# A decoder layer on eight cores: gates, one convolution branch and two output projections moved relative to the last attention iterations

## The chip, the cores and the metric

The kernel runs as one program on the 8 cores of a Trainium2 chip. Core c computes the output of the c-th block of 128 tokens and takes as input the 1024 tokens that end with that block, padded at the front. No core talks to another. The time is the device time of the slowest core in microseconds (us). Each core has TensorE (PE, with its weight loads PEld), VectorE (DVE), ScalarE (ACT), GpSimd (POOL) and SyncE (SP), each with its own queue of instructions in a fixed order, which meet through semaphores.

## The reference

One layer (DEPTH = 1, D_MODEL = 1024, SEQ = 1024) in float32, cut to what the change touches:

```python
def hybrid_mixer(h, ...):
    z = jnp.einsum("btd,de->bte", h, w_in)
    (a_b, a_c, a_u, q, k, v, f_logit, c_val, c_gate, g_a, g_b, g_c) = split_columns(z)
    y_a = a_b * causal_depthwise_conv(a_c * a_u, conv_a)                 # 3 taps
    y_a = jnp.einsum("btc,cd->btd", y_a, w_out_a)
    log_f = jax.nn.log_sigmoid(f_logit + b_forget)
    o = forgetting_attention(q, k, v, log_f)                             # 16 heads of 64
    y_b = jnp.einsum("btc,cd->btd", o, w_out_b)
    u = causal_depthwise_conv(c_val * sigmoid(c_gate), conv_c) + conv_c_bias   # 31 taps
    u = jax.nn.silu(layer_norm(u, ln_c_gain, ln_c_bias))
    y_c = jnp.einsum("btc,cd->btd", u, w_out_c)
    ga, gb, gc = jnp.split(jax.nn.sigmoid(concat([g_a, g_b, g_c]) + b_gate), 3, axis=-1)
    merged = ga * y_a + gb * y_b + gc * y_c
    return jnp.einsum("btd,de->bte", merged, w_o)
```

Around it stand RMS norms with residual sums, a cross-attention to 256 memory tokens, and a SwiGLU feed-forward part. In the attention, `log_f` is summed along the tokens (c) and c[query] - c[key] is added to the scores ahead of a causal softmax.

## The kernel before

**Weights as a stream of tiles.** All weight matrices are cut on the host into tiles of 128 x 1024 float32 (512 KB), stacked in `wt` in the order of use and numbered n = 0 to T_END. SP loads them in that order (`load_tile`, L282) into a ring of RAW = 5 slots (`w_raw`). Each tile is then split into a rounded part and a remainder: ScalarE writes `w_hi` (`split_hi`, L292), and VectorE or POOL writes `w_lo` (`split_lo`, L297). `by_pool(n)` says which of the two. The split tiles stand in a ring of SPLIT = 4. A raw slot is free again when its tile's `w_lo` is written; a split slot is free when TensorE has multiplied its tile. From tile T_RAW = 85 on the raw ring has nine slots (`raw_more`), and from T_SPLIT = 84 on the split ring has five; the added slots lie on memory that the attention uses, so the first load into them waits until it is over. In the queues of ScalarE, VectorE and POOL the splits stand between the other steps: `splits.before(n)` puts there all splits not yet issued whose slot was last held by a tile below n, each with its own waits.

**Three kinds of products.** Every product is three passes (hi x hi, hi x lo, lo x hi). A tile of keys or values works on all 1024 tokens (`column_products`, L319, 48 matmuls of 512 columns). A tile of queries or of a branch works on the core's own 128 tokens and a halo (`two_part_products`, L333 and L336). The gates and the output projections have eight tiles each, of six matmuls of 512 columns (`row_products`, L352, called from `own_gemm`, and from `half_gemm` for w_out_c).

**The attention loop.** Iteration e = 0 to 7 treats pair e of heads and prepares pair e + 1. TensorE runs: scores of head 0, queries of e + 1, scores of head 1 (L603, L605), keys of e + 1, transposes of the probabilities (L411), values of e + 1, the outputs of e (L616), transposes of the values, then branch e + 1: two tiles for c_val and c_gate (`branch_c`) and three for a_c, a_u and a_b (`branch_a`). The scores of head 0 wait for the sum of a_c, those of head 1 for that of a_b, since they share PSUM. Between them VectorE has the row maxima, the scaling of the probabilities, the 31 taps of convolution C in two sums `u_acc` and `u_odd` (L1188), the three taps of convolution A (`conv_a`), remainders (L421), and the steps of a branch: sums of two PSUM parts (L343), the sigmoid of c_gate after ScalarE's exp (L1217, L1219, L1221) and the product for `a_pad`. Iteration 7 has no next pair. Its place is taken by gate B (8 tiles, psum 0) under the softmax and gate C (8 tiles, psum 1) ahead of the outputs.

**The projections.** After the loop come w_out_b, the mean of the layer norm ahead of its last tile (`column_sums`, L670), gate A with the variance sum in it, w_out_a, and w_out_c, each of 8 tiles; the layer norm's steps on VectorE and ScalarE, the gate additions (L1199), the sigmoids and the merging multiplications lie beside these. Then w_o, the memory attention and the feed-forward part follow. The gate biases come as rows spread over the partitions into one buffer `row` (L477), each loaded by POOL once the gate before it was added.

**Decay rows.** The summed log gates are split into `c_st`, 16 rows of two parts in SBUF. POOL copies for each pair and head one row of it into the key tile and one into the query tile by small DMAs (L503, L505).

## Time and profile before

| | |
|---|---|
| time of 3 runs, median (lowest to highest) | 682.4 us (680.82 to 683.35) |
| profiled execution, span on the slowest core (core 0) | 679.2 us; its own time isn't listed beside it |
| spans of the cores | 670.1 to 679.2 us |
| PE / PEld busy | 611.9 us (90%) / 518.9 us (76%) |
| DVE / ACT / POOL busy | 536.4 us (79%) / 377.1 us (56%) / 211.5 us (31%) |
| DMA moved | 117.79 MB, mean 173 GB/s |
| chain that ended last | PE 53%, DVE 29%, DMA 8%, ACT 5%, issue 5% |
| `w_lo` on DVE / on POOL (L297, from `w_raw`) | 88 tiles, mean 1459 ns / 50 tiles, mean 2650 ns |

The span goes from the first to the last instruction of a core. The busy share is an average over stages with different limits, so each stage has to be read by itself. The stages of interest, in us from the span's start: the loop's iterations begin at about 83, 122, 167, 212, 257, 300, 345 and 390; the projections end at 501.4 with w_out_c.

### The profile page before, as it was taken

Reading aid. Unit: us, or ns where it says so; the run is one execution under the profiler, and the core shown is the slowest. Engines: PE = TensorE matmul, PEld = TensorE weight load, DVE = VectorE, ACT = ScalarE, POOL = GpSimd, SP = SyncE. Lnnn points to the kernel's source line nnn. Section 1 sums busy time; section 2 is a strip of 40 time slices with the busy share of each in tenths; the row PEclk is TensorE's granted clock in tenths of the full one; section 3 lists DMA queues with packets and bytes.
Section 4 is the critical chain, followed back from the end, with each engine's and each line's share of the span. In section 5 each row is a group of like instructions: output and inputs, shape, how many; then the busy total and the mean of one; then the engine's idle time right before and its main releaser. Section 6 shows DMA issues by size and latency. Waiting matters only on the chain.

```text
span 679.2 us, 8679 instructions; the slowest of 8 cores (670.1 to 679.2 us)
## 1 busy us (share of the span) xinstructions
PE 611.9 (90%) x3310; PEld 518.9 (76%) x3310; DVE 536.4 (79%) x743; ACT 377.1 (56%) x480; POOL 211.5 (31%) x124
## 2 busy tenths in 40 slices
PE   2999899999999999999999797687878998999995
PEld 1988789788897897888978785466656986777773
DVE  3727997958958969689587889789779756999986
ACT  5628654344534444545434464756485665877774
POOL 2224502203112021040120425535434322666652
PEclk9899899899998999989989989888979997999999
DMA  8812513315115143151241477995999954799991
GB/s 264 271 63 67 185 56 114 111 32 177 41 63 160 58 119 101 34 185 62 73 147 31 126 212 235 263 307 176 274 349 319 280 185 154 258 316 334 331 340 62
DMA packets 33529, 117.79 MB, mean 173 GB/s; under 512 B 4624, under 2 KB 4784, under 8 KB 33488
## 3 DMA queue, kind: packets, MB, share of 16 engines
q1 hardware_dynamic: 31104, 112.74, 52.2%
q0 software_dynamic: 2096, 3.83, 1.8%
q10 hardware_dynamic: 288, 0.68, 0.4%
q8 instruction: 26, 0.43, 0.3%
q14 instruction: 15, 0.12, 0.1%
HBM read 116.55 MB, written 0.52 MB: 172 GB/s over the span
## 4 chain that ended last, share of the span: by engine, by line
PE 53%; DVE 29%; DMA 8%; ACT 5%; issue 5%; SPq 0%; DVEq 0%; ACTq 0%
PE ps L319 26%; DVE w_lo L297 11%; PE ps L352 9%; DMA raw_more<-wt 6%; PE ps L336 5%; PE ps L411 4%; PE ps L616 3%; PE ps L333 3%; ACT w_hi L292 2%; DVE split_more L297 2%; DVE u_acc L1188 2%; DMA xin<-x 2%; PE ps L603 2%; DVE c_sig L1219 1%; DVE u_odd L1188 1%
## 5 line engine op out<-in xcount | busy, mean ns | idle before, releaser
L297 POOL TENSOR_TENSOR w_lo<-w_raw,w_hi 128x1024 fp32r<-128x1024 f32 x50 | 132.4, 2650 | 348.8 <-ACT w_hi L292 348.7
L319 PE MATMUL ps<-h_t,w_hi 128*128 128x512 f32 (+1 forms) x608 | 181.6, 385 | 0.0
L292 ACT ACTIVATE w_hi<-w_raw 128x1024 fp32r<-128x1024 f32 x138 | 142.7, 1053 | 34.0 <-PE ps L352 18.1
L297 DVE TENSOR_TENSOR w_lo<-w_raw,w_hi 128x1024 fp32r<-128x1024 f32 x88 | 127.7, 1459 | 19.1 <-ACT w_hi L292 18.7
L319 PEld LDWEIGHTS ps<-h_t,w_hi 128*128 128x128 f32 x608 | 113.1, 196 | 22.3 <-DVE h_t L421 0.3
L319 PE MATMUL ps<-h_t,w_lo 128*128 128x512 f32 (+1 forms) x304 | 115.4, 379 | 0.0
L336 PE MATMUL ps<-h_t,w_hi 128*128 128x256 f32 (+2 forms) x384 | 95.0, 321 | 1.4 <-DVE w_lo L297 0.9
L319 PEld LDWEIGHTS ps<-h_t,w_lo 128*128 128x128 f32 x304 | 59.4, 195 | 11.6
L333 PE MATMUL ps<-h_t,w_lo 128*128 128x128 f32 (+2 forms) x384 | 65.5, 252 | 0.0
L336 PEld LDWEIGHTS ps<-h_t,w_hi 128*128 128x128 f32 x384 | 60.2, 193 | 2.6 <-DVE w_lo L297 1.2
L333 PEld LDWEIGHTS ps<-h_t,w_lo 128*128 128x128 f32 x384 | 61.4, 190 | 0.0
L297 DVE TENSOR_TENSOR w_lo<-raw_more,w_hi 128x1024 fp32r<-128x1024 f32 x31 | 51.5, 1679 | 6.9 <-ACT w_hi L292 6.8
L292 ACT ACTIVATE w_hi<-raw_more 128x1024 fp32r<-128x1024 f32 x42 | 44.2, 1055 | 16.4 <-DMA raw_more<-wt 12.2
L1188 DVE SCALAR_TENSOR_TENSOR u_acc<-u_pad,par,u_acc 128x128 f32<-128x128 f32 x120 | 52.0, 434 | 0.0
L352 PE MATMUL ps<-w_hi,n_t 128*128 128x512 f32 x140 | 47.6, 403 | 3.0 <-DVE n_t L421 1.9
L950 ACT ACTIVATE prob<-ps,nmax 128x1024 f32<-128x1024 f32 x16 | 17.8, 1113 | 44.9 <-DVE nmax L1269 44.9
L1188 DVE SCALAR_TENSOR_TENSOR u_odd<-u_pad,par,u_odd 128x128 f32<-128x128 f32 x112 | 40.8, 364 | 0.0
L297 POOL TENSOR_TENSOR w_lo<-raw_more,w_hi 128x1024 fp32r<-128x1024 f32 x11 | 29.7, 2699 | 32.8 <-ACT w_hi L292 32.7
L421 DVE TENSOR_TENSOR o_t<-ps,o_t 64x128 fp32r<-64x128 f32 (+1 forms) x18 | 6.0, 333 | 41.6 <-ACT o_t L418 41.3
L352 PE MATMUL ps<-w_hi,h_t 128*128 128x512 f32 x92 | 32.9, 422 | 3.4 <-DVE w_lo L297 2.8
L352 PEld LDWEIGHTS ps<-w_hi,n_t 128*128 128x128 f32 x140 | 26.3, 188 | 10.8 <-DVE n_t L421 2.3
L603 PE MATMUL ps<-kh,qh 128*128 128x512 f32 x64 | 21.0, 456 | 14.1 <-DVE a_y L343 12.7
(226 smaller groups left out, 1104.4 us busy)
## 6 DMA issues: line engine op xcount, KB each, us to landing
w_raw<-wt SPq DMA_DIRECT2D x151, 512.0 KB, 5.1
raw_more<-wt SPq DMA_DIRECT2D x52, 512.0 KB, 8.4
xin<-x SPq DMA_DIRECT2D x8, 512.0 KB, 13.7
row<-rows POOLq DMA_DIRECT2D x5, 512.0 KB, 8.8
mem_in<-mem SPq DMA_DIRECT2D x2, 512.0 KB, 11.5
u_acc<-rows POOLq DMA_DIRECT2D x2, 512.0 KB, 8.2
row<-rows ACTq DMA_DIRECT2D x1, 512.0 KB, 7.2
res<-x SPq DMA_DIRECT2D x1, 512.0 KB, 15.0
```

What stands on the lines that cost most here:

```text
L292: act.activation(weights(n)[HI], raw(n), ACT.Copy).then_inc(w_hi_done, 1)
L297: eng.tensor_tensor(lo, raw(n), hi.bitcast(F32), ALU.subtract).then_inc(w_lo_p if by_pool(n) else w_lo_v, 1)
L319: last = pe.matmul(o, w[a][:, kd * P:(kd + 1) * P], moving(i, kd, b), start=(kd == 0 and a == b), stop=(kd == KD - 1 and a == LO))
L333: pe.matmul(out[:, 0:tokens], w[LO][:, block], moving(kd)[:, HI, :], start=False, stop=False)
L336: last = pe.matmul(both, w[HI][:, block], moving(kd), start=(kd == 0), stop=(kd == KD - 1))
L352: last = pe.matmul(o, stationary[a], w[b][:, c], start=(first and a == b), stop=(final and a == LO))
L411: last = pe.transpose(ps[:, c0 + k * P:c0 + (k + 1) * P], src[:, k * P:(k + 1) * P], ident[:, :])
L603: pe.matmul(o, qh[h][rows_used, plane, :], kh[h][rows_used, plane, i * HALF:(i + 1) * HALF], start=(plane == STACK), stop=(plane == ROWS a ...
L616: last = pe.matmul(psum[2][:, 0:2 * P], vh[:, a, j, :], pt[:, b, j, :], start=(j == 0 and a == b), stop=(j == TB - 1 and a == LO))
L950: act.activation(prob[:, h, :], psum[2 + h][:, :], ACT.Exp, bias=nmax[:, h:h + 1], accum_out=prob_sum[:, h:h + 1]).then_inc(e_ready, 1)
L1188: ins = v.scalar_tensor_tensor(acc, src, w, acc, ALU.mult, ALU.add)
L1219: v.reciprocal(c_sig[:, :], c_sig[:, :]).then_inc(sig_step, 1)
```

## The change

The order of use is no longer that of the stack: `TILE_AT` maps the n-th tile used to its place in `wt`. The order becomes: iteration 4 has gate B (psum 1) between `branch_c(5)` and `branch_a(5)`; iteration 5 has branch 6 and then branch 7; iteration 6 has no branch, and after it gates C (psum 3) and A (psum 1) run; then come both scores of pair 7, seven tiles of w_out_b with the sums of the layer norm among them, the transposes of pair 7's probabilities, w_out_a with pair 7's outputs in its middle, the last tile of w_out_b, and w_out_c. The numbers T_RAW and T_SPLIT, from which the rings are longer, become 105 and 108. POOL splits the odd tiles of gate B as well. The bias rows go directly into three gate buffers, two of them at the start. `c_st` now lies in the memory of `o_t`; POOL writes it to the DRAM tensor `c_rows` and loads the decay rows from there. `mem_in` and `res` are loaded after tile T_OA + 4 instead of T_OC + 4. ScalarE's and VectorE's queues follow the new order. Cut to its core:

```diff
+
...
+W_GB = W_PAIR + PER_PAIR * (PAIRS - 1)
...
+GATE_B_IN = PAIRS - 4
+
+T_K, T_V, T_F, T_Q, T_C, T_A = [use(0)], [use(1)], use(2), [use(3)], [use(4, 2)], [use(6, 3)]
+for e in range(PAIRS - 1):
+    w_pair = W_PAIR + PER_PAIR * e
+    T_Q.append(use(w_pair))
+    T_K.append(use(w_pair + 1))
+    T_V.append(use(w_pair + 2))
+    for b in BRANCHES[e]:
+        w_pair = W_PAIR + PER_PAIR * (b - 1)
+        T_C.append(use(w_pair + 3, 2))
+        if e == GATE_B_IN:
+            T_GB = use(W_GB, KD)
+        T_A.append(use(w_pair + 5, 3))
+T_GC, T_GA = use(W_GC, KD), use(W_GA, KD)
+T_OB, T_OA = use(W_OB, KD - 1), use(W_OA, KD)
+T_OB_LAST = use(W_OB + KD - 1)
+T_OC = use(W_OC, KD)
 T_O = T_OC + KD
 T_XQ = T_O + KD + 2
...
 B_MEM = TB
 B_X1, B_X2, B_OUT = B_MEM + MB, B_MEM + MB + 1, B_MEM + MB + 2
...
 
-    if n <= T_PAIR:
-        return n <= T_F or n in (T_C[0], T_A[0], T_PAIR)
+    if n <= T_Q[1]:
+        return n <= T_F or n in (T_C[0], T_A[0], T_Q[1])
+    if T_GB <= n < T_GB + KD or n >= T_GC and n < T_OC:
+        return n % 2 == 1
     if n < T_GC:
-        return n in T_V or n - 1 in T_A or n in (T_GB, T_GB + 2)
-    if n < T_OA:
-        return n % 2 == 1
-    return n % 3 == 1 and n != T_OC + 1
+        return n in T_V or n - 1 in T_A
+    return n % 3 == 1
 
...
         row_2 = u_flat
...
+        c_st = o_t[:, :, :, :].rearrange("p k s t -> p (k s t)")[0:NH, :].rearrange("p (s t) -> p s t", s=2)
+        c_rows = nc.dram_tensor("c_rows", (NH, 2, T), F32, kind="Internal").ap()
+        gate.append(row)
         mask_f = mean_sb
...
                     tiles += 1
             for n in range(tiles, T_END):
                 load_tile(sp, n)
-                if n == T_OC + 4:
...
+            for g, r in enumerate((R_GATE_B, R_GATE_C)):
+                load_row(r, gate[g][:, :], gate_in)
             pool.wait_ge(n_ready, TB)
-            load_row(R_GATE_B)
+            load_row(R_GATE_A, gate[2][:, :], gate_in)
...
+            pool.wait_ge(c_hi, 1)
+            pool.wait_ge(c_lo, 1)
+            pool.dma_start(c_rows, c_st.bitcast(F32)).then_inc(c_saved, 16)
             for e in range(PAIRS):
-                pool.wait_ge(*((s_ready, 2 * e) if e else (c_lo, 1)))
+                pool.wait_ge(*((s_ready, 2 * e) if e else (c_saved, 16)))
...
-                                   c_st[n:n + 1, :, :].bitcast(F32)).then_inc(rows_in, 16)
+                                   c_rows[n:n + 1, :, :]).then_inc(rows_in, 16)
...
-            splits.before(T_GC + 2)
-            pool.wait_ge(g_added, 1)
-            load_row(R_GATE_C)
-            splits.before(T_OB + 3)
-            pool.wait_ge(g_added, 2)
-            load_row(R_GATE_A)
-            splits.before(T_OA + 3)
-            pool.wait_ge(g_added, 3)
+            splits.before(T_OC - 2)
+            pool.wait_ge(m_done, 1)
             load_row(R_MEM)
...
+                if e == GATE_B_IN + 2:
+                    pe.wait_ge(g_added, 1)
...
+                    if e == PAIRS - 1:
+                        pe.wait_ge(*((ab_ready, e) if i else (au_summed, e)))
                     last_tokens(T_C[e] + i, o, NC_TOK)
...
+                if e == PAIRS - 1:
+                    pe.wait_ge(ac_ready, e)
...
-                    pe.wait_ge(ac_ready, e + 1)
+                    pe.wait_ge(ac_ready, min(PAIRS, e + 2) if e >= PAIRS - 2 else e + 1)
                 else:
-                    pe.wait_ge(ab_ready, e + 1)
+                    pe.wait_ge(ab_ready, min(PAIRS, e + 2) if e >= PAIRS - 2 else e + 1)
+                    if e == PAIRS - 1:
+                        pe.wait_ge(g_added, 2)
...
+                keys(e + 1)
                 for h in range(2):
                     prob_transposes(e, h)
-                if e + 1 < PAIRS:
-                    values(e + 1)
-                else:
-                    pe.wait_ge(v_lo, PAIRS)
-                    own_gemm(pe, T_GC, KD, psum[1], own)
+                values(e + 1)
                 outputs(e)
-                if e + 1 < PAIRS:
-                    value_transposes(e + 1)
-                    branch_c(e + 1)
-                    branch_a(e + 1)
+                value_transposes(e + 1)
...
+                for b in BRANCHES[e]:
+                    branch_c(b)
+                    if e == GATE_B_IN:
+                        pe.wait_ge(v_lo, e + 2)
+                        own_gemm(pe, T_GB, KD, psum[1], own)
+                    branch_a(b)
+            own_gemm(pe, T_GC, KD, psum[3], own)
+            pe.wait_ge(v_lo, PAIRS)
+            own_gemm(pe, T_GA, KD, psum[1], own)
...
+            last = PAIRS - 1
+            scores(last, 0)
+            scores(last, 1)
+            pe.wait_ge(conv_done, KD)
+            pe.wait_ge(g_added, 3)
+            column_sums(psum[1][:, 0:P], u_acc, mean_ps)
+            for k in range(KD - 1):
+                if k == 5:
                     pe.wait_ge(sq_ready, 1)
-                    column_sums(psum[3][:, HALF:HALF + P], u_sq, var_ps)
-            own_gemm(pe, T_GA, KD, psum[1], own, ready_ga)
-
-            def ready_a(k):
-                if k == 0:
-                    pe.wait_ge(y_lo, 1)
-            own_gemm(pe, T_OA, KD, psum[2], lambda k: block(y_t, k), ready_a)
+                    column_sums(psum[1][:, HALF:HALF + P], u_sq, var_ps)
+                out_b(k)
+            for h in range(2):
+                prob_transposes(last, h)
+            pe.wait_ge(y_lo, 1)
+            pe.wait_ge(mean_done, 1)
+            pe.wait_ge(root_done, 1)
+            for k in range(KD):
+                if k == KD // 2:
+                    outputs(last)
+                out_a(k)
+            out_b(KD - 1)
...
+                for b in BRANCHES[e]:
+                    gate_exp(b)
+
+
+            last = PAIRS - 1
+            splits.before(T_OB)
+            softmax_exp(last)
+            act.wait_ge(mean_ps, 1)
+            act.activation(mean_sb[:, :], psum[1][:, 0:P], ACT.Copy, scale=1.0 / D).then_inc(mean_done, 1)
+            splits.before(T_OB + 1)
+            act.wait_ge(gemm_done, T_GA + KD)
             act.wait_ge(y_ready, KD)
             rounded(act, y_t[:, :, HI, :], a_y[:, :, :], y_hi)
...
+            splits.before(T_OB + 3)
             load_table(ACT.Sqrt)
-            splits.before(T_OB + KD - 1)
             act.wait_ge(xc_ready, 1)
             act.activation(u_sq[:, :, :], u_acc[:, :, :], ACT.Square).then_inc(sq_ready, 1)
-            splits.before(T_GA + 2)
+            splits.before(T_OB + 5)
             act.wait_ge(var_ps, 1)
-            act.activation(rstd[:, :], psum[3][:, HALF:HALF + P], ACT.Sqrt, bias=eps[:, 0:1], scale=1.0 / D)\
+            act.activation(rstd[:, :], psum[1][:, HALF:HALF + P], ACT.Sqrt, bias=eps[:, 0:1], scale=1.0 / D)\
                .then_inc(root_done, 1)
...
+            splits.before(T_OA)
+            probs_hi(last)
+            splits.before(T_OA + 2)
             act.wait_ge(zl_ready, KD)
             act.activation(u_sq[:, :, :], u_acc[:, :, :], ACT.Sigmoid).then_inc(zs_ready, 1)
-            splits.before(T_OA + 2)
+            splits.before(T_OA + 4)
+            gate_sigmoid(2, 3)
+            outputs_hi(last)
+            splits.before(T_OA + 6)
             act.wait_ge(z_ready, 1)
             rounded(act, z_t[:, :, HI, :], u_acc[:, :, :], z_hi)
-            splits.before(T_OA + 4)
-            gate_sigmoid(0, 3)
+            splits.before(T_OB_LAST)
+            gate_sigmoid(0, 1)
+            splits.before(T_OC + 1)
+            gate_sigmoid(1, 2)
...
+            for e in range(PAIRS - 1):
...
+                conv_taps(e, range(KC))
+                conv_sum(e)
+                if e + 2 < PAIRS:
                     conv_a(e)
...
+                for b in BRANCHES[e]:
+                    splits.before(T_C[b])
+                    branch_c_val(b)
+                    splits.before(T_C[b] + 1)
+                    branch_c_gate(b)
+                    if e == GATE_B_IN:
+                        splits.before(T_GB + 2)
+                        branch_c_input(b)
+                        splits.before(T_GB + KD)
+                        gate_add(0, psum[1], T_GB + KD)
+                    branch_a_c(b)
+                    splits.before(T_A[b])
+                    if e != GATE_B_IN:
+                        branch_c_input(b)
+                    splits.before(T_A[b] + 1)
+                    branch_a_input(b)
+                    splits.before(T_A[b] + 2)
+                    branch_a_b(b)
+                    if e + 3 == PAIRS:
+                        conv_a(b)
+            last = PAIRS - 1
+            for k in range(KD):
+                splits.before(T_GC + k)
+                conv_taps(last, range(2 * k, 2 * k + 2))
+            splits.before(T_GA)
+            gate_add(1, psum[3], T_GC + KD)
+            for k in range(KD):
+                conv_taps(last, range(2 * KD + 2 * k, min(2 * KD + 2 * k + 2, KC)))
+                splits.before(T_GA + k)
+            conv_sum(last)
+            splits.before(T_GA + KD)
+            gate_add(2, psum[1], T_GA + KD)
+            softmax_max(last)
...
+            softmax_scale(last)
+            splits.before(T_OB + 1)
+            v.wait_ge(mean_done, 1)
+            v.tensor_tensor(u_acc[:, :, :], u_acc[:, :, :], all_tiles(mean_sb), ALU.subtract).then_inc(xc_ready, 1)
+            splits.before(T_OB + 3)
             v.wait_ge(y_hi, 1)
             remainder(v, y_t[:, :, LO, :], a_y[:, :, :], y_t[:, :, HI, :], y_lo)
...
+            splits.before(T_OB + 5)
             v.wait_ge(root_done, 1)
...
+            splits.before(T_OA)
+            probs_lo(last)
...
+            splits.before(T_OA + 4)
             v.wait_ge(zs_ready, 1)
             v.tensor_tensor(u_acc[:, :, :], u_acc[:, :, :], u_sq[:, :, :], ALU.mult).then_inc(z_ready, 1)
-            splits.before(T_OA + 2)
+            outputs_lo(last)
+            splits.before(T_OA + 6)
             v.wait_ge(z_hi, 1)
             remainder(v, z_t[:, :, LO, :], u_acc[:, :, :], z_t[:, :, HI, :], z_lo)
+            splits.before(T_OB_LAST)
+            v.wait_ge(gemm_done, T_OA + KD)
+            v.wait_ge(g_sig, 1)
+            v.tensor_tensor(merged[:, :], psum[1][:, :], gate[2][:, :], ALU.mult).then_inc(m_done, 1)
```

## Rows read from the trace of the kernel before

**Rows 1.** Stretches: busy us of PE, PEld, DVE, ACT, POOL; clock, DMA share, GB/s.

```profile
257.00:300.30 43.30, 41.79 (x250) 36.81 (x251) 34.90 (x68) 20.27 (x27) 7.19 (x6) 1.00 0.33 99
...
390.20:501.40 111.20, 91.02 (x369) 70.68 (x369) 93.61 (x98) 64.53 (x71) 49.95 (x21) 0.88 0.85 255
...
405.50:426.10 20.60, 17.18 (x89) 13.24 (x88) 20.50 (x24) 10.04 (x11) 12.16 (x6) 1.00 0.81 248
...
426.10:451.50 25.40, 16.42 (x59) 12.36 (x58) 21.29 (x25) 14.36 (x16) 12.67 (x6) 0.80 0.98 281
...
451.50:466.00 14.50, 14.50 (x73) 11.86 (x71) 11.81 (x8) 12.38 (x15) 8.81 (x4) 1.00 0.84 270
...
482.80:501.40 18.60, 14.31 (x53) 10.89 (x51) 11.98 (x11) 8.68 (x10) 6.36 (x3) 0.82 1.00 320
```

**Rows 2.** Chain of waits, 390 to 501.5: start, us, what.

```profile
392.40 4.95 PE ps L352 x12
...
408.79 0.26 DVE u_acc L1188
...
455.98 1.78 PE ps L670 x16
...
457.76 8.38 PE ps L352 x36
...
475.29 16.55 DMA raw_more<-wt
```

**Rows 3.** Timeline of POOL and PE at the start; landing of L503's loads.

```profile
67.43 0.55 POOL L503 DMA_DIRECT2D kh<-c_st  x1 [1.38 <-DVE c_st L421]
...
74.08 1.18 PE L603 MATMUL ps<-kh,qh 128*128 128x512 f32 x4 [1.39 <-DVE qh L1161]
...
DMA to landing us min/median/max: 1.8/2.5/3.9
```

**Rows 4.** Timeline of DVE and POOL at the branches.

```profile
80.81 0.33 DVE L1221 TENSOR_TENSOR u_pad<-u_pad,c_sig 128x160 f32<-128x160 f32 x1
...
339.76 1.15 DVE L1219 RECIPROCAL c_sig<-c_sig 128x160 f32<-128x160 f32 x1
...
340.29 2.38 POOL L297 TENSOR_TENSOR w_lo<-w_raw,w_hi 128x1024 fp32r<-128x1024 f32 x1 [4.78 <-ACT w_hi L292]
...
340.95 1.91 DVE L1221 TENSOR_TENSOR u_pad<-u_pad,c_sig 128x160 f32<-128x160 f32 x1
...
342.78 1.21 DVE L297 TENSOR_TENSOR w_lo<-w_raw,w_hi 128x1024 fp32r<-128x1024 f32 x1
```

**Rows 5.** Timeline of DVE and PE where an iteration ends.

```profile
340.59 1.11 PE L603 MATMUL ps<-kh,qh 128*128 128x512 f32 x4
...
343.91 0.42 DVE L343 TENSOR_REDUCE a_pad<-ps 128x130 f32<-128x260 f32 x1
...
344.57 0.42 DVE L343 TENSOR_REDUCE a_y<-ps 128x128 f32<-128x256 f32 x1
...
345.14 1.61 PE L603 MATMUL ps<-kh,qh 128*128 128x512 f32 x4 [1.51 <-DVE a_y L343]
...
374.83 1.04 PE L411 MATMUL ps<-ident,v_t 128*128 128x128 f32 x8
...
385.42 1.11 PE L603 MATMUL ps<-kh,qh 128*128 128x512 f32 x4
...
390.25 2.05 PE L603 MATMUL ps<-kh,qh 128*128 128x512 f32 x4 [3.65 <-DVE a_y L343]
```

**Rows 6.** Timeline of PE around gate C.

```profile
407.23 0.48 PE L352 MATMUL ps<-w_hi,h_t 128*128 128x512 f32 x1
...
423.24 3.03 PE L616 MATMUL ps<-pt,vh 128*128 128x256 f32 x24
```

**Rows 7.** Timeline of DVE: the layer norm's scales.

```profile
463.56 6.40 DVE L1351 TENSOR_SCALAR u_acc<-u_acc,par 128x128 f32<-128x128 f32 x8
```

**Rows 8.** DMA issues from 405.5 to 426.1: count, size, median us to landing.

```profile
w_raw<-wt SPq DMA_DIRECT2D x10, 512.0 KB, 6.1
```

More of the change, by code:

```diff
@@ L79 @@
 T_END = n
+use(len(TILE_AT), T_END - len(TILE_AT))
 C_CONVC = 0
@@ L942, in _, with softmax_exp @@
             gate_exp(0)
-            for e in range(PAIRS):
+            def softmax_exp(e):
                 for h in range(2):
-                    if e + 1 == PAIRS:
-                        splits.before(T_GB + 1 + h)
                     act.wait_ge(m_ready, 2 * e + h + 1)
@@ L971, in _ @@
                 for h in range(2):
                     rounded(act, o_t[head(h), e, HI, :], psum[2][head(h), head_cols(h)], o_hi)
[L973 to L980 removed]
+            for e in range(PAIRS - 1):
+                softmax_exp(e)
+                queries_hi(e + 1)
+                keys_hi(e + 1)
+                keys_copy(e + 1)
+                probs_hi(e)
+                values_out(e + 1)
+                outputs_hi(e)
+                values_hi(e + 1)
+                for b in BRANCHES[e]:
+                    gate_exp(b)
@@ L1265, in _, with softmax_max @@
             branch_c_input(0)
-            for e in range(PAIRS):
+            def softmax_max(e):
                 for h in range(2):
```

194 lines of the change are left out of this document (57 added, 137 removed).

## The prediction

> **What bounds the kernel now.** The table by stages comes first [rows 1]. In an attention iteration (257.0 to 300.3) TensorE is busy 41.8 of 43.3 us and the DMA share is 0.33: TensorE sets the pace and the transfers have room. In the stretch that ends with w_out_c (390.2 to 501.4, 111.2 us) it turns round: TensorE is busy 91.0 us at a mean granted clock of 0.88, VectorE 93.6 us, and the DMA share is 0.85. This stretch holds 48 row-product tiles (gates B and C, w_out_b, gate A, w_out_a, w_out_c). The chain of waits shows what one costs when nothing is late: 36 matmuls, six tiles, in 8.38 us, 1.40 us a tile [rows 2]; 48 of them are 67 us. The rest of the chain there holds a DMA of 16.55 us [rows 2] and VectorE steps. So the projections are held up by transfers and by VectorE, the loop is held up by TensorE, and the change moves work from the former into the latter.
>
> Times below are of one execution, whose slowest core spans 679.2 us; its own time isn't listed beside its span. The median of the runs is 682.4 us, so 3.2 us lie around the span, and I subtract from 682.4.
>
> **Start (+1 us).** The decay rows now go to a DRAM tensor before POOL reads them back. Before, POOL issues the first row load at 67.43, and four issues and 2.5 us of landing later the rows are there, about 72; the first scores start at 74.08, behind VectorE [rows 3]. The write adds its own landing. No row shows a write of 128 KB; the nearest, these small loads, land in 1.8 to 3.9 us [rows 3]. Taking 3 us, the rows arrive at about 75: +1 us (0 to +3). POOL's split for the next queries tile waits behind the reads too; its 2.4 us are within the upper bound.
> For such a transfer the Trainium skill (DMA: Bandwidth & Descriptors, "Anatomy of one DMA") has a fixed cost of about 2.0 us plus the bytes at 436 GB/s, an estimate of 2.3 us here, by which this term would be +0.3 us; no run here shows it.
> The two gate rows loaded early are issued behind POOL's third split, when the x blocks are in; I cost them at nothing (with that cover gone: 0.5 MB each at 248 GB/s [rows 1], 2 us each).
>
> **Gate B in iteration 4 (+14 us).** Eight tiles on TensorE are 8 x 1.40 = 11.2 us. Their first halves are split under the value product, but the later ones are not ahead. POOL takes four at 2.38 us, VectorE four at 1.21 [rows 4]: a pair takes 3.6 us where TensorE wants 2.8. That the two engines work in file and not side by side shows in one row: u_pad takes 1.91 us when POOL runs from 340.29 to 342.67, and 0.33 us when POOL is idle [rows 4]. Three pairs late by 0.8, plus the sigmoid steps (1.15 and 0.33 us [rows 4] and a short one) that VectorE has between the halves, give 4 us of waits. One gap goes: scores (h=1) waited 1.51 us for a_y [rows 5], because VectorE did the sigmoid steps last; now they lie under gate B, and about 0.5 us of it is left. 11.2 + 4 - 1 = 14 us. Below: no waits and no gap, 9.7. Above: the pace of gate C before, eight tiles from 407.2 to 423.2 [rows 6], 16 us, and 2 us of sigmoid steps, 18. DMA isn't the limit: its share is 0.33 here. New waits: the gate addition sits in VectorE's queue ahead of the a_c sum, so scores (h=0) of iteration 5 starts some 0.6 us late, counted above.
>
> **Branch 7 in iteration 5 (+3.5 us, and +1 us of clock).** Its five tiles run 9.5 us on TensorE (in iteration 6 from 375.9, the end of the value transposes, to the scores at 385.4 [rows 5]) and leave iteration 6, so they cost nothing in total. But they now wait for branch 6's PSUM halves to be summed: TensorE is done with branch 6 when it starts the scores at 340.6, VectorE sums a_pad at 343.9 and a_y at 344.6 [rows 5]. Before, scores (h=0) and the queries filled this. One POOL tile less lies in the way (V comes later), so the sum is at about 342.9: 2.3 us, then 1.2 us for a_y. Bounds 0 and 6. conv_a(6) and conv_a(7) (1.4 us each) run where TensorE has 11 us of keys. After gaps like these TensorE runs some microseconds at half clock (12 matmuls in 4.95 us, at the 1.2 GHz level, behind the 3.65 us gap [rows 2, 5]): +1 us.
>
> So the value transposes of pair 7, which end at 375.9 before, end at 375.9 + 1 + 14 + 9.5 + 3.5 + 1, about 405 us.
>
> **From there to the end of w_out_c (84 us, before 116).** Before it is 501.4 - 375.9 = 125.5 us, 9.5 of them the branch. TensorE's work after is 40 x 1.40 = 56 us, two scores of 1.11 [rows 5], two sums of 1.78 [rows 2], some 5 of transposes and outputs: 67 us. What it waits for, in three parts:
> - Gates C and A, 16 tiles: 29 us. Before, gates B and C went from 392.4 to 423.2, 30.8 us [rows 2, 6], also with the first tiles loaded ahead; less 1.7 us of probability transposes (405.5 to 407.2 [rows 1, 6]) and 2.2 us of half clock (4.95 for two tiles, not 2.8), plus 2 us for taps (31 instead of 20 beside them).
> - From the last gate tile to the first of w_out_c: 39 us. ScalarE's queue rules: split of the last tile, gate addition, two maxima, exp (7 us), mean, four splits or roundings at 1.05, table, square: 14 us; sums and two tiles 4.6; transposes 1.7; rounding and remainder of the probabilities 3.4; the layer norm's eight steps 3 to 6.4 [rows 7]; sigmoid, product, two splits, z_t, each 1.1 to 1.2: 36 to 41 in all with waits for POOL. All w_out_b but one and w_out_a lie under it. The softmax waits that broke this stretch before now lie beside w_out_b. The split of w_out_b's fifth tile queues behind ScalarE's exp and is done some 10.7 us after the last gate tile; TensorE has four tiles ready till 10.8.
> - w_out_c: 16 us, between 11.2 at pace and 18.6 before [rows 1]. POOL's wait for m_done ahead of the R_MEM row sits in front of its tile 109; 1 us at most.
> Bounds 76 to 91. Sum: 405 + 84 = 489 against 501.4, about -13 us. After it everything is as before; I let it shift.
>
> **Rivals.**
> *TensorE's pace* (-22 us, 660). If the softmax and layer norm hide wholly under the projections, the tail is 67 + 8 = 75. For it: gate A before ran 14.5 us with TensorE busy 14.50 [rows 1]. Against: that had nine raw slots; now five last until tile 105.
> *The port* (no change, 685). If everything VectorE and POOL do between SBUF operands runs in file, the tail needs 19 x 2.4 (POOL) + 21 x 1.2 + 31 taps x 0.26 [rows 2] + about 12 of other such steps = 91 us; before, the same count is 102 of 111.2, 9 idle. 91 + 9 = 100 us, and 16 more than 84 is +3 us. For it: VectorE is busy 20.50 of 20.60 us from 405.5 on [rows 1]. Against: reads of PSUM go on beside POOL, and the stage idled on transfers too.
> The Trainium skill (SBUF — State Buffer, "SBUF: two separate sides") states this as a rule: an exclusive lock for a whole instruction, for which VectorE contends with two SBUF inputs. The trace agrees (1.91 against 0.33 us above).
> *The small ring* (slower, 691). The nine-slot ring begins at tile 105 instead of 85, as it lies on attention's tiles. A slot comes free when its tile is split, and the splits of w_out_b, w_out_a and w_out_c queue behind softmax and layer norm steps; then the loads stop and start again 6 us late (w_raw lands in 6.1 us [rows 8]). The w_out_b stretch before went so, eight tiles in 25.4 us, 3.2 us a tile [rows 1]. At 3.2 the 24 projection tiles take 77 us, the tail 29 + 77 = 106: +9 us. It decides from 2.8 us a tile. Against: the transfers have TensorE's scores and sums to catch up in.
>
> **Numbers.** Forecast 669 us (own range 661 to 676): 0.47. TensorE's pace: 0.16. Port: 0.20, mostly no change. Small ring: 0.13. Other: 0.04. What a measurement can tell from no change is 0.5%, 3.4 us. Faster: 0.47 + 0.16 + 0.03 of the port + 0.02 = 0.68. Same: 0.12 + 0.02 = 0.14. Slower: 0.05 + 0.13 = 0.18. The range goes from under TensorE's pace, 656, into the port's slower side, 688.
>
> **What would show it.** Iteration 4 some 57 us with TensorE waiting for w_lo twice or more inside gate B; a gap of 2 to 4 us for a_pad or a_y before branch 7; gates C and A in 27 to 31 us; w_out_b free of long stalls for VectorE; layer norm, not a transfer, releasing w_out_c. Wrong if a DMA releases most w_out tiles (ring), if VectorE and POOL alternate without idle from 405 to the end (port), or if iteration 4 takes 62 us or more.

## The result: no gain

Measured in its own runs, the changed kernel takes 685.94 us against 681.18 (medians); the ratio is 1.0062 (95% 1.0032 to 1.0092). Ratios leave out runs in which the cores of one die ran at a lower clock, such as one of 714 us here. Two more measurements on other occasions gave 1.0002 (0.9974 to 1.0031) and 0.9988 (0.9962 to 1.0014). So it is no faster; whether it is slower by some tenths of a per cent these three don't settle. The forecast of 669 us was wrong; 685 us was the price of the rival "the port".

The head of the page of the kernel after (busy us, share of the span, instructions); its profiled execution took 690.28 us:

```profile
span 688.5 us, 8684 instructions; the slowest of 8 cores (675.4 to 688.5 us)
...
PE 613.4 (89%) x3310; PEld 519.7 (75%) x3310; DVE 534.9 (78%) x739; ACT 377.5 (55%) x479; POOL 219.5 (32%) x129
```

TensorE and VectorE are as busy as before, POOL 8 us more. The slowest core lies 9 us behind every other, so I read stages from all cores: the median over the eight, of when TensorE ends the step named (us from the start of the span). "POOL silent" means that VectorE does the remainders that POOL had in these stages.

| | before | after | POOL silent: before (f2) | POOL silent: after (e13) |
|---|---|---|---|---|
| scores of pair 4 | 258.4 | 261.9 | 251.0 | 251.4 |
| scores of pair 5 | 302.9 | 321.4 | 293.6 | 306.4 |
| scores of pair 6 | 346.9 | 379.8 | 336.1 | 361.4 |
| value transposes of pair 7 | 375.8 | 407.8 | 364.1 | 389.3 |
| w_out_c | 497.0 | 500.8 | 474.3 | 475.1 |

The loop is 32.0 us longer (forecast 29), the part behind it 28.2 us shorter (121.2 to 93.0; forecast 41.5). The last two columns belong to the experiments.

The stages of the kernel after on core 0, at that core's own times, with the columns of [rows 1]: gate B in iteration 4; gates C and A; from there to w_out_c; w_out_c. In the median of the cores they take 17.4, 34.8, 43.5 and 15.0 us.

```profile
291.80:309.30 17.50, 13.78 (x52) 10.17 (x51) 14.64 (x9) 8.37 (x9) 11.21 (x5) 0.90 0.69 213
405.00:440.00 35.00, 25.97 (x99) 18.82 (x98) 33.71 (x37) 17.71 (x17) 22.07 (x8) 0.95 0.60 184
440.00:484.80 44.80, 35.05 (x179) 28.61 (x177) 37.80 (x41) 31.13 (x37) 20.54 (x8) 0.96 0.76 235
484.80:498.90 14.10, 13.67 (x53) 10.39 (x53) 13.69 (x11) 8.90 (x10) 6.77 (x4) 0.88 0.97 284
```

In the second row VectorE is busy 33.71 of 35.00 us and TensorE only 25.97. What fills VectorE shows in the timeline of the same core (start, us, engine, operation):

```profile
410.87 2.39 POOL L324 TENSOR_TENSOR w_lo<-w_raw,w_hi 128x1024 fp32r<-128x1024 f32 x1
...
410.93 2.42 DVE L1232 TENSOR_SCALAR u_odd<-u_pad,par 128x128 f32<-128x128 f32 x1
...
413.27 0.34 DVE L1235 SCALAR_TENSOR_TENSOR u_acc<-u_pad,par,u_acc 128x128 f32<-128x128 f32 x1
...
413.79 1.21 DVE L324 TENSOR_TENSOR w_lo<-w_raw,w_hi 128x1024 fp32r<-128x1024 f32 x1
413.88 3.38 POOL L324 TENSOR_TENSOR w_lo<-w_raw,w_hi 128x1024 fp32r<-128x1024 f32 x1 [0.62 <-ACT w_hi L319]
...
414.93 2.48 DVE L1235 SCALAR_TENSOR_TENSOR u_acc<-u_pad,par,u_acc 128x128 f32<-128x128 f32 x1
```

A tap takes 0.34 us when POOL is idle, and 2.42 or 2.48 us, to the end of POOL's step, when it isn't. At 413.79 VectorE was first, and POOL's remainder takes 3.38 us, not 2.39: each waits for the other's whole step. A blocked step counts as busy, so VectorE's 96% busy share in that row is not 96% work.

### The profile page after: what moved, and what is told of

Same layout as the page of the kernel before. It is cut to its first block, busy times and chain, and to the rows that moved or that the text cites. A ratio compares the mean times of both kernels' runs of the same rounds, so it can differ in the third digit from the quotient of the medians.

```text
span 688.5 us, 8684 instructions; the slowest of 8 cores (675.4 to 688.5 us)
## 1 busy us (share of the span) xinstructions
PE 613.4 (89%) x3310; PEld 519.7 (75%) x3310; DVE 534.9 (78%) x739; ACT 377.5 (55%) x479; POOL 219.5 (32%) x129
## 4 chain that ended last, share of the span: by engine, by line
PE 55%; DVE 25%; DMA 11%; ACT 4%; issue 4%; SPq 0%; POOL 0%; ACTq 0%; DVEq 0%; POOLq 0%
PE ps L346 29%; DVE w_lo L324 11%; PE ps L379 8%; DMA w_raw<-wt 8%; PE ps L363 5%; PE ps L438 4%; PE ps L360 3%; PE ps L651 3%; ACT w_hi L319 2%; DMA xin<-x 2%; DVE u_acc L1235 2%; PE ps L638 2%; DVE split_more L324 2%; DVE c_sig L1266 1%; DVE u_odd L1235 1%
## 5 line engine op out<-in xcount | busy, mean ns | idle before, releaser
L324 POOL TENSOR_TENSOR w_lo<-w_raw,w_hi 128x1024 fp32r<-128x1024 f32 x58 | 152.2, 2628 | 357.0 <-ACT w_hi L319 357.0
L319 ACT ACTIVATE w_hi<-w_raw 128x1024 fp32r<-128x1024 f32 x150 | 156.1, 1055 | 54.7 <-DMA w_raw<-wt 24.4
L324 DVE TENSOR_TENSOR w_lo<-w_raw,w_hi 128x1024 fp32r<-128x1024 f32 x92 | 136.5, 1488 | 27.1 <-ACT w_hi L319 26.8
L363 PE MATMUL ps<-h_t,w_hi 128*128 128x320 f32 (+2 forms) x384 | 97.9, 329 | 4.0 <-DVE a_pad L370 2.1
L360 PE MATMUL ps<-h_t,w_lo 128*128 128x160 f32 (+2 forms) x384 | 67.1, 257 | 0.0
L324 DVE TENSOR_TENSOR w_lo<-raw_more,w_hi 128x1024 fp32r<-128x1024 f32 x26 | 47.8, 1844 | 10.8 <-ACT w_hi L319 10.7
L379 PE MATMUL ps<-w_hi,h_t 128*128 128x512 f32 x96 | 35.4, 433 | 12.8 <-DVE w_lo L324 10.9
L319 ACT ACTIVATE w_hi<-raw_more 128x1024 fp32r<-128x1024 f32 x34 | 35.7, 1058 | 12.4 <-DMA raw_more<-wt 7.5
L448 DVE TENSOR_TENSOR o_t<-ps,o_t 64x128 fp32r<-64x128 f32 (+1 forms) x18 | 6.0, 333 | 42.7 <-ACT o_t L445 42.5
L379 PEld LDWEIGHTS ps<-w_hi,h_t 128*128 128x128 f32 x96 | 19.5, 203 | 21.4 <-DVE w_lo L324 13.9
L445 ACT ACTIVATE kh<-ps 64x1024 fp32r<-64x1024 f32 x16 | 16.4, 1023 | 32.4 <-PE ps L346 32.2
```

What stands on the lines that cost most here:

```text
L319: act.activation(weights(n)[HI], raw(n), ACT.Copy).then_inc(w_hi_done, 1)
L324: eng.tensor_tensor(lo, raw(n), hi.bitcast(F32), ALU.subtract).then_inc(w_lo_p if by_pool(n) else w_lo_v, 1)
L360: pe.matmul(out[:, 0:tokens], w[LO][:, block], moving(kd)[:, HI, :], start=False, stop=False)
L363: last = pe.matmul(both, w[HI][:, block], moving(kd), start=(kd == 0), stop=(kd == KD - 1))
L379: last = pe.matmul(o, stationary[a], w[b][:, c], start=(first and a == b), stop=(final and a == LO))
L445: act.activation(dst, src, ACT.Copy, scale=scale).then_inc(done, 1)
```

## The experiments

Ratios are to the kernel before on the same chip. "Moved to VectorE" is always one condition in by_pool, which says whose step a tile's remainder is. Stage times are medians over the cores unless a core is named; a stage's length is the difference of two such medians.

**The base again (c1, c2).** The kernel after, unchanged.

> The kernel after, unchanged, as the base for the three kernels beside it on the same chip: ratio 1.003 to 1.009 as measured, first scores at 79, w_out_c ending near 501 us in the median of the cores.

> The kernel after, unchanged, a third time: 1.0062 and 1.0002 so far. By the marks of the cores (first scores 3.2 to 3.8 us late, w_out_c ending 2.7 to 3.8 us late) 1.004.

1.0002 and 0.9988 (intervals above). The 1.004 that I read from the stages is not confirmed; for c1 the first scores end at 79.6 and w_out_c at 499.7.

**The start (e1).**

```diff
-            pool.dma_start(c_rows, c_st.bitcast(F32)).then_inc(c_saved, 16)
-                pool.wait_ge(*((s_ready, 2 * e) if e else (c_saved, 16)))
+                if e:
+                    pool.wait_ge(s_ready, 2 * e)
+                if e == 1:
+                    pool.wait_ge(c_saved, 16)
+                rows_of = c_rows if e else c_st.bitcast(F32)
...
+                if e == 0:
+                    pool.dma_start(c_rows, c_st.bitcast(F32)).then_inc(c_saved, 16)
```

> The kernel after, with pair 0's decay rows read straight from SBUF (the DRAM tensor is still written, behind them, for pairs 1 to 7). Round trip theory: the first scores were 3.2 us late (75.8 to 79.0, median of the cores) only because the rows wait for the DRAM write; they start at about 76 again and the whole is 3 us shorter, ratio to the kernel before 1.002. Rival: the start is late for POOL's queue (the early gate rows, the new places of its splits), which stays: first scores at 79, ratio 1.006.

The first scores start at 75.3 (after 77.7, before 74.6) and end at 76.3 (after 79.5, before 75.7); w_out_c ends 1.7 to 2.8 us earlier than in c1 and after; ratio 0.9972 (0.9936 to 1.0008). By the start the round trip theory holds; the ratio agrees but is not sharp enough to carry it alone.

**VectorE and POOL (e2, e7, e5).** e2 moves gates C and A to VectorE, e7 gate B, e5 all from gate C to the last of w_out_b.

```diff
-    if T_GB <= n < T_GB + KD or n >= T_GC and n < T_OC:
+    if T_GC <= n < T_OB:            # e2
+        return False
+    if T_GB <= n < T_GB + KD or n >= T_OB and n < T_OC:
         return n % 2 == 1
...
+    if T_GB <= n < T_GB + KD:       # e7
+        return False
...
+    if T_GC <= n < T_OC:            # e5
+        return False
```

> The kernel after, with the remainders of all 16 tiles of gates C and A on VectorE and none on POOL. Port theory (VectorE's and POOL's steps on SBUF operands run in file): gates C and A took 34.8 us for about 6 x 2.4 (POOL) + 6 x 1.2 + 31 taps x 0.34; with POOL silent, 12 x 1.2 + 31 x 0.28 + 1.2 = about 25 us of VectorE, so 26 to 29 us, and a ratio of 0.997. Rival, work bound (the two engines do run side by side, VectorE is simply full): 8 more remainders of 1.2 us on it, 34.8 + 9.6 = 44 us, ratio 1.02.

> The kernel after, with gate B's eight remainders in iteration 4 all on VectorE. Port theory: TensorE's waits inside gate B (3.5 us for w_lo) go and the sigmoid steps are not held up by POOL: 12 to 13.5 us from first tile to last, not 17.4; w_out_c ends 4 us earlier, ratio 1.000. Work bound: VectorE has 4 x 1.2 us more and the a_pad sum comes later, so 18 to 20 us, ratio 1.008.

> The kernel after, with the remainders of all 32 tiles from gate C to the last of w_out_b on VectorE (only w_out_c keeps its share on POOL). The run with gates C and A alone on VectorE brought these from 34.8 to 27.2 us, so the port theory stands there; this asks for the 43.5 us behind them. Port theory: the layer norm's steps beside POOL (y_t 3.39, u_acc 2.44 and 3.43 us) fall to 1.2 each, 5.7 us less on the chain, and the stretch from the last gate tile to w_out_c takes 38 to 40 us; ratio about 0.993. Work bound: 8 more remainders of 1.2 us on a VectorE that is busy 36.5 of the 43.5 us: 45 to 48 us, ratio 1.000. Transfers: ScalarE's waits for w_raw (5.3 us) set it, 43 to 45 us, ratio 0.997.

The stretch of gates C and A of e2, and of gate B of e7, both at the times of core 0:

```profile
405.00:432.20 27.20, 25.46 (x100) 17.36 (x99) 27.11 (x45) 16.79 (x17) 2.03 (x1) 1.00 0.79 246
```

```profile
296.10:308.50 12.40, 11.76 (x50) 8.95 (x50) 10.18 (x12) 8.16 (x9) 1.60 (x1) 1.00 0.77 239
```

Gates C and A fall from 34.8 to 27.2 us (27.2 to 30.6 on the single cores) though VectorE has eight remainders more, gate B from 17.4 to 12.4. The work bound rival said 44 and 18 to 20 us. Ratios: e2 0.9952 (0.9917 to 0.9987), e7 0.9957 (0.9929 to 0.9986), e5 0.991 (0.9874 to 0.9945). In one point e5 missed: the stretch from the last gate tile to w_out_c came to 42.2 us, not 38 to 40 (c1: 43.9). So POOL's silence is worth 7.5 us in the gates and under 2 us behind them; there TensorE still waits for the gate addition (4.0 us in e5 on its slowest core, 3.7 on core 0), which stands behind the last remainders in VectorE's queue.

**Transfers (e4, e6, e11).** e4 issues the loads of mem and x at w_out_c again; e6 (on the kernel after) and e11 (on e10, below) cut the loads of 21 tiles to an eighth and so leave out part of the projections; every engine keeps its instructions.

```diff
-                if n == T_OA + 4:     # e4
+                if n == T_OC + 4:
...
+            c = slice(0, P) if T_OB <= n < T_OC + KD and raw_slot(n) < RAW else slice(0, T)   # e6, e11
-            sp.dma_start(raw(n), wt[TILE_AT[n]])
+            sp.dma_start(raw(n)[:, c], wt[TILE_AT[n]][:, c])
```

> The kernel after, with the three loads of mem and x issued behind the fifth tile of w_out_c again and not behind that of w_out_a. Transfer theory: these 1.5 MB, issued at 457.8 to 458.7, stand ahead of the w_raw tiles, and ScalarE waits 4.57 us for w_raw at 470.6, which puts the sigmoid of the layer norm and so z_t late: that wait falls to under 2 us, w_out_c starts 2 to 4 us earlier than 485.8, ratio 1.002. Rival, the ring: a tile's slot comes free when the tile is split, and the splits queue behind softmax and layer norm steps, so the wait stays, and the memory norm is late besides: ratio 1.006 to 1.010.

> The kernel after, with only 128 of 1024 columns loaded of the 21 tiles from w_out_b to the fifth of w_out_c (the rest of each slot keeps older weights, so part of the projections is left out); same instructions on every engine. Transfer theory (the small ring and its late loads): ScalarE's waits for w_raw (5.3 us on core 0, 11.9 and 17.5 us on the chain of the slowest core) go, w_out_c starts at 481 to 482 and not at 485.8, ends at 495, ratio 0.997. Port theory: the waits go but VectorE's chain (the gate addition, two maxima, layer norm) stays: w_out_c starts at 485 to 486, ratio 1.004.

> The fastest kernel so far (e10, ratio 0.973) with only 128 of 1024 columns loaded of the 21 tiles from w_out_b to the fifth of w_out_c (part of the projections is left out; instructions unchanged). In the kernel after, the same cut gained nothing, VectorE and POOL being in the way. Theory that transfers are the limit behind that one: ScalarE waits 14.8 us for w_raw in e8 from 401 on, w_out_c takes 17 to 18.6 us at a DMA share of 1.0; with thin loads w_out_c takes 13 us and ends 4 us or more earlier than in e10 (484.8), ratio 0.966. Rival, VectorE (w_lo, z_t) still sets it: within 1 us, ratio 0.972.

From the last gate tile to w_out_c in e6, core 0:

```profile
441.90:487.40 45.50, 35.36 (x179) 29.20 (x177) 41.17 (x41) 30.91 (x37) 21.98 (x8) 0.92 0.21 69
```

The DMA share is 0.21, not 0.76, and the stretch is no shorter on this core (45.5 us, 44.8 in the kernel after) and 0.8 us shorter in the median (42.7, 43.5): ratio 1.0037 (1.0013 to 1.0062). e4 gained nothing either, 1.004 (1.0004 to 1.0075). There w_out_c starts at 485.9, as in the kernel after, but takes 20.5 us on core 1 (15.2 in the kernel after, at granted clocks of 0.971 and 0.976), with ScalarE waiting for raw_more: with these loads beside it, w_out_c does wait for transfers. e11 is 0.9748 (0.9712 to 0.9784) against 0.9729 for the same kernel with whole loads, and w_out_c takes 16.9 us against 16.8. The kernel after has such waits (ScalarE stands 4.57 us for w_raw before its step at 470.61, core 0); without them the stretch is nearly as long. The small ring falls. My theory that transfers stand second in line is not borne out by e11's ratio, though its w_out_c ends 1.9 us earlier than that of e10 (482.9, 484.8), a difference too small for the two ratios to show.

**Gate B's place (e3, e9).** e3 is the kernel after with gate B behind the loop; e9 the same with the reliefs of e8, below.

```diff
-        if e == GATE_B_IN:
-            T_GB = use(W_GB, KD)
-T_GC, T_GA = use(W_GC, KD), use(W_GA, KD)
+T_GB, T_GC, T_GA = use(W_GB, KD), use(W_GC, KD), use(W_GA, KD)
...
+            pe.wait_ge(k_lo, 2 * PAIRS)
+            own_gemm(pe, T_GB, KD, psum[0], own)
             own_gemm(pe, T_GC, KD, psum[3], own)
```

> The kernel after, with gate B taken out of iteration 4 and put back behind the loop, ahead of gates C and A (its sum in the bank that w_out_b uses later); the 31 taps of branch 7 are spread over 24 tiles, not 16. Iteration 4 falls from 59.5 to 43.5 us. Port theory: behind the loop 8 tiles more cost 4 x 2.4 + 4 x 1.2 + 1.2 for the addition = 15.6 us, as the taps come out the same: ratio 1.006, no change from the kernel after. TensorE's pace: 8 x 1.40 = 11.2 us, so 4.7 us shorter, ratio 0.999. My prediction's step (gate B gained where it was put, since behind the loop it cost 15.4 us and hides nothing): 1 to 2 us longer, ratio 1.008.

> The kernel with the three edits (e8), and gate B behind the loop instead of in iteration 4. In iteration 4 its eight tiles took 12.4 us on VectorE's remainders, and the two branch-6 waits about it 1 us; behind the loop 8 tiles at the pace of gates C and A on VectorE (27.2 us / 16 = 1.7 us) are 13.6 us. Theory of equal places: within 1.5 us of e8. Theory that the transfers rule behind the loop (DMA share 0.85 there, 0.33 in an iteration): 2 to 4 us longer than e8, ratio 0.985.

Three gates behind the loop take 46.7 us, so gate B costs 11.9 there, and iteration 4 is 15.9 us shorter (59.5 to 43.6). The 4 us between are spent again behind the gates: w_out_c ends at 499.7, as in c1. Ratio 0.9987 (0.9955 to 1.0019). In e9 w_out_c ends at 487.5, in e8 at 488.1; ratios 0.9855 (0.983 to 0.9881) and 0.9805 (0.9763 to 0.9848), not clearly apart. Within what these runs can tell, gate B's eight tiles cost the same in either place.

**Both kernels relieved (e8, f1, e10).** e8 is e1, e7 and e5 in one; f1 is the kernel before with its remainders from gate B to the end of w_out_a moved to VectorE; e10 is e8 with the mean's sum in the bank that w_out_b takes next, ahead of the last gate addition:

```diff
-            pe.wait_ge(g_added, 3)
-            column_sums(psum[1][:, 0:P], u_acc, mean_ps)
+            column_sums(psum[0][:, 0:P], u_acc, mean_ps)
+            pe.wait_ge(mean_done, 1)
...
-        return n in T_V or n - 1 in T_A or n in (T_GB, T_GB + 2)     # f1
-    if n < T_OA:
-        return n % 2 == 1
+        return n in T_V or n - 1 in T_A
+    if n < T_OC:
+        return False
```

> The kernel after with three edits at once: pair 0's decay rows read from SBUF, and the remainders of gate B and of all 32 tiles from gate C to the last of w_out_b on VectorE. If the three act at separate places, their gains add up: 3.2 (start) + 4.4 (gate B) + 8.2 us (end of w_out_c) as measured one by one, so w_out_c ends near 484 us and the ratio is 0.981. Rival, a common limit behind them (the transfers of w_out_c, the die's clock): only the largest shows, ratio 0.990.

> The kernel before with the same relief alone: the remainders of all its tiles from gate B to the last of w_out_a on VectorE. If the port bounds the kernel before too, 19 POOL tiles of 2.4 us become 1.2 us on VectorE and its stretch from 392 to 497 us loses 5 us and more, ratio 0.993 or below; then the part of the gain that is the change's own is e8 against this. If transfers bound the kernel before there (the DMA wait of 16.55 us on its chain, DMA share 0.85), it stays at 0.998 to 1.002.

> The kernel with the three edits (e8), and the layer norm's mean taken ahead of the last gate addition: its sum goes to the bank that w_out_b uses next, so it waits for the convolution alone, and ScalarE copies it ahead of the two exps. TensorE waited 4.0 us for VectorE's gate addition there. If that wait is what w_out_b and the layer norm wait for, w_out_c ends 2.5 to 3.5 us earlier than in e8, ratio 0.977. Rival: the chain runs over VectorE's maxima, scales and subtraction, which stay in file, so under 1 us, ratio 0.980.

e8 0.9805, as the sum of its parts. But f1, the old order with the same relief, is 0.9829 (0.98 to 0.9858), and its w_out_c ends 1.8 us earlier than e8's (486.3, 488.1). That settles the main question against my order. e10 is 0.9729 (0.9713 to 0.9746): w_out_c ends 3.3 us earlier. No run shows what an earlier mean would do in the old order.

**POOL silent throughout (e12, f2, e13, e14).** e12 is e10 with POOL's two remainders per attention iteration moved too; f2 and e13 are the kernel before and the kernel after (rows from SBUF, no early mean) with this relief; e14 is e12 with those behind w_out_b moved as well.

```diff
     if n < T_GC:
-        return n in T_V or n - 1 in T_A
+        return False
-    return n % 3 == 1
+    return False                    # e14
```

> The kernel e10 with the two remainders per attention iteration that POOL still has moved to VectorE, so that POOL does none from iteration 0 to the end of w_out_b. Port theory for the waits at the branches of iteration 5 (4.6 us for VectorE's a_pad and a_y sums): 1 to 2 us less there and some tenths in each iteration, value transposes of pair 7 ending at 398 and not 401.5, ratio 0.968. Rival, TensorE's pace in the loop (busy 41.8 of 43.3 us): no change, 0.973.

> The kernel before with all remainders from the first attention iteration to the last of w_out_a on VectorE (the relief of f1, 0.983, and that of the loop besides). In the kernel after the loop's relief gave 0.973 to 0.957, 1.6 %: here then 0.967. If the relief of the loop works only on the branches as the change has moved them, 0.980.

> The kernel after with the same relief throughout and the decay rows from SBUF, without the early mean: against f2 this is the change itself with the port out of the way. If the change moves work at its cost there too (e8 0.9805 against f1 0.983): 0.964, within 0.4 % of f2. If my forecast's order (projections beside softmax and layer norm) pays once the port is free: f2 at 0.975 and this at 0.963, 1 % and more apart.

> The fastest kernel so far (e12, 0.9565) with the third of the remainders behind w_out_b that POOL still has on VectorE too, so that POOL splits nothing from the first iteration on. Port theory: 30 and more remainders of 2.4 us leave VectorE free, 3 to 6 us less behind w_out_c, ratio 0.950. Rival, TensorE and the transfers (DMA share 0.78 to 0.99 there) set the pace and VectorE has 1.2 us more for each: 0.957 to 0.962.

e12 0.9565 (0.9537 to 0.9594), f2 0.9626 (0.9569 to 0.9683), e13 0.9643 (0.9593 to 0.9692), e14 0.9489 (0.9438 to 0.954), 650.0 us against 685.7: faster than the kernels before and after. The intervals of e12 and f2 overlap, and those of f2 and e13 do. e12 gained three times what I expected of it, in the loop (value transposes of pair 7 at 389.7, e10: 401.5). An iteration of e12, to be read beside the first of [rows 1]:

```profile
162.20:204.80 42.60, 41.85 (x252) 36.87 (x252) 34.49 (x70) 20.39 (x27) 2.41 (x4) 1.00 0.30 100
```

TensorE's work is the same 41.8 us, in 42.6 us and not 43.3. Over all seven iterations the medians say more: from the end of the first scores (75.7; f2 76.4) to that of pair 7's (386.3; f2 374.6) the kernel before takes 44.4 us an iteration and f2 42.6. [Rows 1] shows one of its shorter iterations. The one ahead of it, on the same core:

```profile
212.20:257.00 44.80, 43.31 (x250) 37.95 (x251) 34.86 (x68) 20.28 (x27) 7.19 (x6) 0.96 0.33 95
```

The mean granted clock is 0.96 there, so TensorE runs some of it at 1.2 GHz and not 2.4, and the same matmuls keep TensorE busy for 43.3 us and not 41.8. Each iteration of the kernel before has a wait of 1.5 us for a_y (core 0); in f2 it is 0.7 us, and from the second iteration on all take 42.5 us at a clock of 1.00. So part of the 1.8 us is the wait and part is TensorE at its lower clock. Over the whole kernel TensorE's 3310 matmuls take 604.2 us before and 593.5 in f2, 605.2 after and 596.0 in e13 (medians): some 10 us of each gain.

The head of the page of f2:

```profile
span 658.1 us, 8679 instructions; the slowest of 8 cores (648.0 to 658.1 us)
...
PE 603.8 (92%) x3310; PEld 516.4 (78%) x3310; DVE 520.8 (79%) x774; ACT 378.6 (58%) x480; POOL 128.2 (19%) x93
```

That of e13:

```profile
span 655.8 us, 8685 instructions; the slowest of 8 cores (649.2 to 655.8 us)
...
PE 596.1 (91%) x3310; PEld 504.8 (77%) x3310; DVE 524.4 (80%) x773; ACT 377.0 (57%) x479; POOL 136.3 (21%) x95
```

And of e14:

```profile
span 648.2 us, 8685 instructions; the slowest of 8 cores (641.8 to 648.2 us)
...
PE 599.2 (92%) x3310; PEld 508.7 (78%) x3310; DVE 520.0 (80%) x806; ACT 377.1 (58%) x479; POOL 44.7 (7%) x62
```

Against the kernel after, VectorE of e14 has 67 instructions more, remainders of 1.2 us, some 80 us of work, and is busy 15 us less. So by this estimate about 95 us of its 534.9 were waiting for POOL. VectorE's groups by line and form say where (count, busy us, mean ns of one, idle time before). In the kernel after:

```profile
L324 DVE TENSOR_TENSOR w_lo<-raw_more,w_hi 128x1024 fp32r<-128x1024 f32 x26 | 47.8, 1844 | 10.8 <-ACT w_hi L319 10.7
...
L1276 DVE TENSOR_TENSOR a_pad<-a_pad,a_c 128x130 f32<-128x130 f32 x8 | 9.9, 1235 | 0.3
L1268 DVE TENSOR_TENSOR u_pad<-u_pad,c_sig 128x160 f32<-128x160 f32 x8 | 9.8, 1226 | 0.3
...
L1266 DVE RECIPROCAL c_sig<-c_sig 128x160 f32<-128x160 f32 x8 | 9.2, 1153 | 0.3
...
L448 DVE TENSOR_TENSOR y_t<-a_y,y_t 128x1024 fp32r<-128x1024 f32 x1 | 3.4, 3394 | 0.0
...
L370 DVE TENSOR_REDUCE a_pad<-ps 128x130 f32<-128x260 f32 x8 | 3.3, 418 | 0.0
```

The same groups in e14:

```profile
L324 DVE TENSOR_TENSOR w_lo<-raw_more,w_hi 128x1024 fp32r<-128x1024 f32 x34 | 40.9, 1221 | 3.5 <-ACT w_hi L319 3.2
...
L1272 DVE RECIPROCAL c_sig<-c_sig 128x160 f32<-128x160 f32 x8 | 9.2, 1153 | 0.3
...
L370 DVE TENSOR_REDUCE a_pad<-ps 128x130 f32<-128x260 f32 x8 | 3.4, 422 | 0.0
...
L1274 DVE TENSOR_TENSOR u_pad<-u_pad,c_sig 128x160 f32<-128x160 f32 x8 | 2.6, 325 | 0.3
L1282 DVE TENSOR_TENSOR a_pad<-a_pad,a_c 128x130 f32<-128x130 f32 x8 | 2.4, 295 | 0.3
...
L448 DVE TENSOR_TENSOR y_t<-a_y,y_t 128x1024 fp32r<-128x1024 f32 x1 | 1.2, 1219 | 0.0
```

Steps with two SBUF inputs fall to between a quarter and two thirds (a_pad 1235 to 295 ns, y_t 3394 to 1219); the sum from PSUM (418, 422) and the reciprocal (1153) stay.
The Trainium skill (SBUF — State Buffer, "SBUF: two separate sides") has this as an exclusive lock between VectorE and GpSimd, held for the whole instruction; the trace agrees, in both directions. It also warns (Perfetto Trace Analysis, "Optimizing Scalar/DVE Operations") that moving work between these two might not help; here taking 67 remainders off POOL is the larger part of 5%.

## Why the prediction was wrong

The sum put the end of w_out_c 12.4 us earlier (501.4 to 489); the stages show it 3.8 later (497.0 to 500.8). Of the 16.2 us between, 2.9 lie in the loop, 4.3 behind it in the kernel before, and 9.0 behind it in the kernel after. Of the signs that the prediction named, the port's is what showed: VectorE and POOL alternate through gates C and A (405 to 440 on core 0) with TensorE waiting.

**Start: mis-sized.** +1 us said (0 to +3). The first scores start 3.0 us later (74.6 to 77.7) and end 3.8 later (75.7 to 79.5): behind the longer wait they take 2.05 us, not 1.18 (core 0). The write took 3.8 us on core 0, near the 3 I used. What failed was the slack: I let the rows arrive at 72, issue plus the median landing of [rows 3], and the scores wait for VectorE until 74.08. The last of the four rows landed at 73.5; there was 0.6 us to spare, not 2. The sum had no place for what comes on top: POOL's remainder, now behind the row loads, runs beside VectorE's two qh steps, which take 3.20 us and not 0.78. On core 0 they end at 76.28, behind the last row (76.1), and the scores start at 76.48; on three of the eight cores the qh steps are what the scores wait for last, on five the rows. By the Trainium skill (DMA: Bandwidth & Descriptors, "Anatomy of one DMA") I had worked out an estimate of 2.3 us for the write; here it is 3.8. The timeline of POOL, VectorE and TensorE of the kernel after on core 0:

```profile
67.70 0.52 POOL L531 DMA_DIRECT2D c_rows<-o_t  x1 [1.65 <-DVE o_t L448]
71.75 0.52 POOL L536 DMA_DIRECT2D kh<-c_rows  x1 [3.53 <-DMA c_rows<-o_t]
...
73.08 3.20 DVE L1208 SCALAR_TENSOR_TENSOR qh<-q_f,qh 64x128 fp32r<-64x128 f32 x2
...
73.76 2.36 POOL L324 TENSOR_TENSOR w_lo<-w_raw,w_hi 128x1024 fp32r<-128x1024 f32 x1
...
76.48 2.05 PE L638 MATMUL ps<-kh,qh 128*128 128x512 f32 x4 [3.80 <-DVE qh L1208]
```

The write among its DMA issues (count, size, median us to landing):

```profile
c_rows<-o_t POOLq DMA_DIRECT2D x1, 128.0 KB, 3.8
```

**Gate B: right in mechanism and nearly in size.** +14 said, +15.0 measured (iteration 4, 44.5 to 59.5 between ends of scores; TensorE waits 3.7 us for w_lo inside it on core 0). e7 shows that the waits are the file of VectorE and POOL.

**Branch 7: right in size.** 4.5 us of waits and clock said, 4.9 measured (iteration 5, 44.0 to 58.4, less 9.5). With POOL silent 3.0 are left (e13), so some of it was the port's too.

**Behind the loop: the step that failed, in three terms (84 us said, 93.0 measured, and 125.5 taken for a stage of 121.2).**
Gates C and A took 34.8 us, not 29. I scaled the 30.8 us of gates B and C before, adding 2 us for taps. But by_pool, in the diff, gives POOL 8 of these 16 tiles, where it had 6 of 16 before; and [rows 4] had shown what a POOL step does to one beside it. I used the row for gate B and not here. e2 shows 27.2 us without POOL.
From the last gate tile to w_out_c it took 43.5 us, not 39 (36 to 41). POOL's silence gave 1.7 us of that (e5 against c1), the early mean 1.4 (40.8 in e8, 39.4 in e10); the rest I didn't separate.
w_out_c took 15.0 us, where 16 was said.
The kernel before was taken from core 0 alone, whose w_out_c ended at 501.4. The median over the cores is 497.0: 4.3 us of the forecast gain were that core's own. Its w_out_c took 18.6 us, with ScalarE waiting 7.6 us for raw_more (core 1: 13.5 and 3.1), the late transfer of [rows 2].

**What lies deeper.** I read the stage behind the loop as waits that another order would fill. With POOL silent that is tested: the old order needs 110.2 us there and the new one 85.8, 24.4 less; the loop is 25.2 us longer (table, f2 and e13). Work moved at what it costs. The port took 11.0 us of that stage in the old order (121.2 to 110.2) and 7.2 in the new one (93.0 to 85.8), so both orders lose time to it. "The loop is held up by TensorE", in the first part, was too simple as well: TensorE is busy 41.8 of 43.3 us in [rows 1], yet POOL's two remainders cost about 1.8 us an iteration between the first scores and the last, part of it as TensorE's own time at the lower clock.

**The rivals.** The port was right in mechanism and too narrow in place; that its total of 685 came out is in part luck, as its tail was 7.0 us too long, the loop 2.9 us too short and the stage before 4.3 us too long, and these cancel: its price was worked out for the tail, at 100 us (93.0 measured), and it stands in the loop and behind w_out_c as well (from the end of w_out_c to the median of the cores' spans e14 takes 171.7 us, 645.5 less 473.8, and e12 178.4, 651.6 less 473.2). I held against it that PSUM reads go on beside POOL, which is so, and that the stage idled on transfers, which e6 shows to be worth 0.8 us of 43.5. The small ring fell with e6 and e11, TensorE's pace with the 34.8 us of gates C and A, where 16 tiles at 1.40 are 22.4.
